# Decoder step on one core: the projections of a head as seven block products instead of two times sixteen matmuls

## Chip, core and metric

The kernel runs on one core of a Trainium2 chip. The metric is the device time of one execution in microseconds (us). Before the change: 1842.98 us, median of 3 runs (1840.84 to 1843.53).

The engines are PE (TensorE: matmuls, with PEld for the loads of its weights), DVE (VectorE), ACT (ScalarE), POOL (GpSimd) and SP, whose queue issues most DMAs. PE reads from SBUF and writes to PSUM, which has 8 banks of 512 fp32 columns; DVE and ACT read both. Everything is fp32.

## What is computed

One layer of a hybrid decoder for 256 prompt tokens and 8 sequences of 4 sample tokens, 288 columns in all (`TOK`), with `D_MODEL` 2048:

```
h    = rms_norm(x, g_mix)
proj = h @ w_in                               # 2048 x (2*1024 + 3*1024 + 1024 + 16)
a_u, a_v, qkv, z, a_dec, b_beta = split(proj)
u = gelu(a_u);  v_a = group_layer_norm(gelu(a_v))
out_a = u * (tril(w_s) v_a + b_s)             # 8 groups of 128 channels
q, k, v = split(silu(causal_conv4(qkv)))
o = gated_delta_rule(l2_norm(q), l2_norm(k), v, g, beta, s0)   # 8 heads of 128 channels
out_b = rms_norm(o) * silu(z)
x = x + concat(out_a, out_b) @ w_out
x = x + hierarchical_moe(rms_norm(x))         # 32 experts, two a token
x = x + (p @ w_ple) * sigmoid(rms_norm(x) @ w_ple_gate);  y = rms_norm(x)
```

For each of 8 heads the projection gives six pieces of 128 channels by 288 tokens: `Q`, `K`, `V` (before the convolution), `VA` and `U` (the two halves of the gated part) and `Z` (the gate of the delta part).

## The kernel before

**Stages.** The prompt and sample rows are normed and turned into `hT` (128 channels x 16 groups x 288 tokens). Then 8 heads follow in a loop on each engine (seven turns and one written out), then the output projection, the routing, 16 pairs of experts, the per-layer gate and the end.

**A piece** is 16 matmuls that sum over the 16 groups of channels: 128 x 128 weights from a ring slot, 288 columns of `hT` (class `Projection`, line 639; each matmul is issued by the helper in line 612). Two PSUM banks alternate. `piece_out` (line 1304) empties a bank on ACT: `Q`, `K`, `V` as two copies each into `raw`, `VA` and `U` with a GELU, `Z` with a SiLU. `piece_mm` counts finished pieces, `piece_ev` emptied ones; a piece may start when the one before the last is emptied. The first four pieces of head 0 are made ahead of the loop (`AHEAD`). In the loop each head therefore computes, one piece after the other, its own `U` and `Z` and then `Q`, `K`, `V`, `VA` of the next head.

**The order of the work** is written out by hand on every engine. PE has a chain of 22 dependent steps in a head; behind each stands `next_head()`, which deals the number of projection matmuls that `FILL` gives for that step (96 in all; `LAST_FILL` for the last head, where 32 remain and matmuls of the output projection follow). The chain on PE: transposes of `VA`, of the state of the convolution (line 615), column sums of the squares of q and k (with `C("ones")`), transposes and products of q, k, v (lines 776 and 780), then six levels of a block inversion with two steps each, the solved rows, and the steps of the state. Beside it DVE does the convolution (lines 1764 and 1768), the clipped differences of decays (1778), the centred rows of `VA` (1783 to 1789), q and k times their norms (1793, 1794), decays and masks (1798 to 1831) and the levels (1841 to 1851). ACT does the SiLU of the convolved rows, squares, norms (`rstd`, a logarithm and an exponential), exponentials, and the copies of the levels; `pieces_out()` on ACT mirrors `next_head()` on PE, step by step, so that a bank is emptied in the step in which its piece is done. ACT and DVE work in the order of their instructions, as does SP, which waits for a piece's matmuls before it loads the next weights into its slot (line 382). A function that needs another table makes ACT load it first (ACT_TABLE_LOAD). POOL does nothing in the heads.

After the loop the ring's slots carry chunks of `w_out`, and, as these are used, the first chunks of the experts.

```
FILL = [15, 9, 12, 9] + [3, 2] * 5 + [2, 2] + [4, 4, 4, 4, 3]     # line 93
last = mm(ps[:, s % 2, 0:TOK], slot(s)[:, k * P:(k + 1) * P], rows[:, k, :], k == 0, k == KT - 1)
```

## Time and profile before

| | |
|---|---|
| median of 3 runs | 1842.98 us |
| the profiled execution | 1846.08 us, span 1844.3 us |
| mean granted clock of TensorE | 0.994 |
| busy: PE, weight loads, DVE, ACT, POOL | 1748.6, 897.5, 538.4, 387.9, 19.5 us |
| read from HBM | 521.58 MB, 289 GB/s over the span |

Busy times are sums over a whole execution with stages of different kinds. The span is from the first to the last instruction; the execution's own time is a little longer. Two times of before are compared best within one kind: run against run, or profile against profile. A matmul of fp32 is two records in the profile, a transpose one. The end of a matmul is modelled, so distances from start to start are used. Times in the rows are us from the start of the span.

### The profile page before, as it was taken

To read this page: it belongs to the slowest core of one execution; us is meant where nothing else is said; L and a number is where in the kernel's file an instruction comes from. 1 tells how busy PE (TensorE), PEld (TensorE's weight loads), DVE (VectorE), ACT (ScalarE), POOL (GpSimd) and SP (SyncE) were. 2 spreads that over 40 slices of the span, in tenths; PEclk is the share of its full clock that TensorE was granted. 3 is DMA by queue.
4 is the path that set the end of the run, shared out by engine and by line. 5 is a ranking of instruction groups with operands and counts; after the bars stand their busy time and mean duration, and the time that the engine had idled before them with its cause. 6 is when DMAs were issued, how large, how long until landed. Compare 5 with 4: busy or idle time off the path is not lost.

```text
span 1844.3 us, 22450 instructions
## 1 busy us (share of the span) xinstructions
PE 1748.6 (95%) x7892; PEld 897.5 (49%) x7892; DVE 538.4 (29%) x1670; ACT 387.9 (21%) x912; POOL 19.5 (1%) x37
## 2 busy tenths in 40 slices
PE   8999999999989999999999999999999989999998
PEld 6777777777765334333333333333333333333443
DVE  3443443543442002123303231223212330322113
ACT  1433542452441113201110001001100111101303
POOL 0000000000000000000000000000000000000000
PEclk9999999999999999999999999999999999999999
DMA  9343442544332824799999999999999999999411
GB/s 296 91 131 100 134 134 82 138 128 113 84 127 89 341 92 174 327 427 427 427 428 427 427 428 427 427 427 428 427 427 428 426 427 425 425 425 379 166 46 52
DMA packets 209630, 522.38 MB, mean 283 GB/s; under 512 B 18800, under 2 KB 139624, under 8 KB 158192
## 3 DMA queue, kind: packets, MB, share of 16 engines
q1 hardware_dynamic: 199328, 516.29, 71.7%
q0 software_dynamic: 2304, 4.86, 0.7%
q10 hardware_dynamic: 7968, 0.83, 0.3%
q8 instruction: 19, 0.31, 0.1%
q14 instruction: 11, 0.09, 0.0%
HBM read 521.58 MB, written 12.28 MB: 289 GB/s over the span
## 4 chain that ended last, share of the span: by engine, by line
PE 74%; DMA 19%; DVE 3%; ACT 2%; issue 1%; SPq 0%; DVEq 0%; ACTq 0%
PE ps L612 70%; DMA ring<-in_w_down_dram 18%; PE ps L615 3%; DVE ring L1768 1%; ACT ring L1263 1%; DVE hb L1895 1%; DMA pp_rows<-hb 1%; PE ps L1117 0%; DVE ring L1764 0%; DMA x<-in_x_prompt_dram 0%; SPq L507 0%; ACT hb L1263 0%; PE ps L780 0%; PE ps L776 0%; DVE mixT L1903 0%
## 5 line engine op out<-in xcount | busy, mean ns | idle before, releaser
L612 PE MATMUL ps<-ring,hT 128*64 128x512 f32 x2048 | 456.2, 596 | 25.9 <-DMA ring<-in_w_up_dram 25.8
L612 PE MATMUL ps<-ring,mixT 128*64 128x512 f32 (+2 forms) x1408 | 366.8, 600 | 37.7 <-DMA ring<-in_w_down_dram 26.6
L612 PE MATMUL ps<-hT,ring 128*128 128x288 f32 x1440 | 384.3, 413 | 0.0
L612 PEld LDWEIGHTS ps<-hT,ring 128*128 128x128 f32 x1440 | 264.5, 192 | 66.6 <-issue 1.9
L612 PEld LDWEIGHTS ps<-ring,hT 128*64 128x64 f32 x2048 | 145.9, 137 | 309.3 <-issue 306.7
L612 PEld LDWEIGHTS ps<-ring,mixT 128*64 128x64 f32 (+2 forms) x1408 | 126.3, 144 | 242.3 <-issue 241.0
L612 PE MATMUL ps<-ring,hb 128*128 128x512 f32 (+2 forms) x448 | 138.5, 551 | 0.0
L612 PE MATMUL ps<-mixT,wpT 128*128 128x512 f32 (+1 forms) x384 | 130.3, 601 | 0.0
L1263 ACT ACTIVATE hT<-ps 128x512 f32<-128x512 f32 (+1 forms) x76 | 37.5, 494 | 330.1 <-PE ps L612 244.4
L612 PEld LDWEIGHTS ps<-ring,hb 128*128 128x128 f32 (+2 forms) x448 | 60.7, 166 | 77.6 <-issue 74.9
L2097 DVE TENSOR_TENSOR x<-x,ps 128x512 f32<-128x512 f32 x128 | 87.7, 687 | 24.2 <-PE ps L612 22.5
L612 PEld LDWEIGHTS ps<-ring 128*128 128x128 f32 (+3 forms) x576 | 82.1, 183 | 24.8 <-issue 5.8
L2046 DVE TENSOR_SCALAR hT<-ps,gJ 128x128 f32<-128x128 f32 x128 | 36.0, 343 | 195.6 <-PE ps L615 195.6
L612 PE MATMUL ps<-ring 128*128 128x128 f32 (+5 forms) x576 | 89.9, 277 | 0.1
L612 PEld LDWEIGHTS ps<-mixT,wpT 128*128 128x128 f32 (+1 forms) x384 | 49.7, 162 | 79.1 <-issue 53.9
L1263 ACT ACTIVATE ring<-ps 128x256 f32<-128x256 f32 (+3 forms) x130 | 36.4, 317 | 198.0 <-PE ps L612 198.0
L2077 DVE COPY mixT<-ps 128x512 f32<-128x512 f32 x16 | 11.1, 692 | 218.3 <-PE ps L612 218.3
L1263 ACT ACTIVATE wpT<-ps 128x288 f32<-128x288 f32 (+2 forms) x19 | 7.2, 384 | 317.7 <-PE ps L1117 313.2
L1263 ACT ACTIVATE mixT<-ps 128x512 f32<-128x512 f32 x32 | 19.1, 597 | 227.4 <-PE ps L612 227.4
L1263 ACT ACT_TABLE_LOAD x47 | 60.3, 1283 | 18.3 <-PE ps L612 16.5
L1263 ACT ACTIVATE hb<-ps 128x288 f32<-128x288 f32 (+2 forms) x75 | 27.9, 376 | 96.9 <-PE ps L612 53.4
L2069 DVE TENSOR_TENSOR mixT<-hT,ps 128x256 f32<-128x256 f32 x16 | 6.7, 421 | 133.3 <-ACT hT L1263 133.3
(256 smaller groups left out, 1115.7 us busy)
## 6 DMA issues: line engine op xcount, KB each, us to landing
ring<-in_w_gate_dram SPq DMA_DIRECT2D x128, 1024.0 KB, 22.5
ring<-in_w_up_dram SPq DMA_DIRECT2D x128, 1024.0 KB, 24.4
ring<-in_w_down_dram SPq DMA_DIRECT2D x128, 1024.0 KB, 21.9
ring<-in_w_in_dram SPq DMA_DIRECT2D x48, 1024.0 KB, 5.5
ring<-in_w_out_dram SPq DMA_DIRECT2D x16, 1024.0 KB, 11.0
ring<-in_w_ple_gate_dram SPq DMA_DIRECT2D x16, 1024.0 KB, 13.3
hb<-in_state_delta_dram SPq DMA_DIRECT2D x8, 512.0 KB, 5.3
out_dram<-hb SPq DMA_DIRECT2D x8, 512.0 KB, 4.0
```

The costliest lines, as they stand in the source:

```text
L612: return pe.matmul(out, lhsT, rhs, start=start, stop=stop)
L615: return pe.transpose(out, in_, C("ident", n, n))
L1263: return act.activation(out, in_, func, **kw)
L1768: last = st(out=acc[:, s, 0:RAW - PAD], in0=raw[:, s, j:j + RAW - PAD], scalar=hcw[:, j, s:s + 1], in1=acc[:, s, 0:RAW - PAD], op0=ALU.mul ...
L1895: last = st(out=Snew[:, b, :], in0=Sold[:, b, :], scalar=eG[:, at:at + 1], in1=ps[:, 3 + b // 2, (b % 2) * P:(b % 2 + 1) * P], op0=ALU.mul ...
L2046: last = ts(xT[:, k, :], ps[:, j, i * P:(i + 1) * P], gJ[:, k:k + 1], None, ALU.mult)
L2069: tt(hx[:, 0], sg[:, 0], up(6), ALU.mult).then_inc(M["h0"], 1)
L2077: cp(yx[:, 512:1024], ps[:, 1, :]).then_inc(M["y_v"], 1)
L2097: tt(xs, xs, ps[:, ((4, 5), (6, 7), (0, 1), (2, 3))[n][t], :], ALU.add).then_inc(M["add"], 1)
```

## The change

The projection of two pieces (a "couple": `U` and `Z`, `Q` and `K`, `VA` and `V`) is computed as one 2 x 2 block product with seven products in place of eight: the weights' two pieces and two halves of the 16 channel groups (`KH` = 8) make four blocks, the two halves of the channel groups and the two halves of the 288 tokens (`HALF` = 144) make four blocks of `hT`. A product is 8 matmuls with 144 columns, so a couple takes 56, a head 168 (`FILL` sums to that) and the last head 56.

- Three sums of blocks of `hT` are formed once on DVE ahead of the loop (`fS1`, `fS2`, `fS4`), and a fourth is written over a block of `hT` right ahead of the first head.
- Four sums of weights a couple are formed by DVE with 1024 columns each (`formed`), two into `fT1` and `fT2`, two over the weights themselves in the ring; twelve a head, at written places in DVE's order.
- ACT empties each product into SBUF (`product_out`), POOL adds the products into `raw`, `vaT`, `uT`, `zs` (`half_sum`, 7 to 9 additions a couple), and ACT does GELU or SiLU on the sums afterwards, in place: `U` and `Z` in the first level, `VA` at the end of the head.
- The sums and the emptied products lie in `x`, which is loaded again by SP in the last head; the residual addition waits for it.
- PE transposes the state of the convolution before the rows of `VA`, with more matmuls in between; `FILL[0]` goes from 15 to 39 matmuls (of half the columns).
- SP loads the two pieces of a couple together once its seven products are done.

The diff, cut to its core; the comments behind `#` that name an engine or a place are added here.

```diff
-FILL = [15, 9, 12, 9] + [3, 2] * 5 + [2, 2] + [4, 4, 4, 4, 3]
+HALF = TOK // 2
+KH = KT // 2
+COUPLES = ((U, Z), (Q, K), (VA, V))
+PRODUCTS = 7
+P1, P2, P6, P5, P7, P3, P4 = range(PRODUCTS)
+FILL = [39, 12, 18, 10] + [5, 4] * 2 + [5, 3] + [5, 4] + [5, 3] + [4, 3] + [7, 7, 7, 7, 5]
+FILL.append(HEAD_PRODUCTS * KH - sum(FILL))
-LAST_FILL = [8, 3, 6, 5] + [3, 2] * 2 + [2, 1] * 4 + [3] * 6
+LAST_FILL = [14, 5, 11, 9, 5, 4, 5, 3] + [2, 1] * 4 + [3] * 6
...
+            class Products:
...
+                    if j == P1:
+                        for s in COUPLES[i]:
+                            pe.wait_ge(ring_in[s], snap(h * 16 + (32 if i else 16)))
+                    pe.wait_ge(prod_a, snap(h * HEAD_PRODUCTS + (HEAD_PRODUCTS + max(0, PRODUCTS * i + j - 1))))
+                    if j == P6:
+                        formed(2)
+                    if j == P7:
+                        formed(3)
+                    if j == P4:
+                        formed(4)
...
+                        weights, rows = {
+                            P1: (w_half(first, 0), hT[:, 0:KH, 0:HALF]), P2: (w_half(first, 1), hT[:, KH:, 0:HALF]),
+                            P6: (fT2, fS2), P7: (w_half(second, 0), hT[:, 0:KH, HALF:]), P5: (fT1, fS1),
+                            P3: (w_half(second, 1), fS4), P4: (w_half(first, 0), hT[:, KH:, HALF:])}[j]
+                        last = mm(ps[:, (PRODUCTS * i + j) % 2, 0:HALF], weights[:, k, :], rows[:, k, :], k == 0, k == KH - 1)
...
-                gemm.go(4)
-                pe.wait_ge(piece_ev, snap(h * PIECES + (VA + 1)))
+                gemm.go(6)
+                pe.wait_ge(E["cs_r"], h1)
+                tr(ps[0:81, 4, 0:P], cs[:, :, :].rearrange("p s c -> p (s c)"), P).then_inc(E["in_T"], 1)
+                gemm.go(8)
+                pe.wait_ge(act_r, snap(h * 3 + 3))
...
-                next_head(4)
+                next_head(14)
...
+                def product_out(i, j):                       # ACT
+                    n = PRODUCTS * i + j
+                    act.wait_ge(piece_mm, snap(h * HEAD_PRODUCTS + (AHEAD + n + 1)))
+                    if j == P1:
+                        act.wait_ge(prod_p, snap(h * HEAD_PRODUCTS + (HEAD_PRODUCTS + PRODUCTS * i)))
+                    f(product[j], ps[:, n % 2, 0:HALF]).then_inc(prod_a, 1)
                 def pieces_out():
+                    dealt = FILL if fill else LAST_FILL
+                    if step[0] == product_step(dealt, 0, P4) + 2:
+                        act.wait_ge(prod_p, snap(h * HEAD_PRODUCTS + (HEAD_PRODUCTS + PRODUCTS)))
+                        f(uT, uT, ACT.Gelu_apprx_tanh).then_inc(act_r, 1)
+                        f(zs, zs, ACT.Silu).then_inc(act_r, 1)
+                    for i in range(3 if fill else 1):
+                        for j in range(PRODUCTS):
+                            if product_step(dealt, i, j) == step[0] and (step[0], i, j) != (0, 0, P5):
+                                product_out(i, j)
...
                 f(sq[:, :, :], qkvT[:, 0:2, :], ACT.Square).then_inc(E["sq_r"], 1)
+                if fill:
+                    product_out(0, P5)
...
+                evicted(P2)                                  # POOL, a couple
+                half_sum(first, 0, product[P1], product[P2]).then_inc(prod_p, 1)
+                evicted(P6)
+                pool.tensor_tensor(product[P6], product[P1], product[P6], ALU.add).then_inc(prod_p, 1)
+                evicted(P7)
+                summed(2)
+                pool.tensor_tensor(product[P7], product[P6], product[P7], ALU.add).then_inc(prod_p, 1)
+                evicted(P5)
+                summed(3)
+                half_sum(second, 1, product[P7], product[P5]).then_inc(prod_p, 1)
+                pool.tensor_tensor(product[P6], product[P6], product[P5], ALU.add).then_inc(prod_p, 1)
+                evicted(P3)
+                summed(5)
+                half_sum(second, 0, product[P6], product[P3]).then_inc(prod_p, 1)
+                evicted(P4)
+                half_sum(first, 1, product[P7], product[P4]).then_inc(prod_p, 1)
...
+            def formed(i, n, h1, count):                     # DVE
+                first, second = COUPLES[i]
+                if n == 1:
...
+                    last = tt(fT1, w_half(second, 0), w_half(first, 0), ALU.subtract)
+                elif n == 2:
...
+                    last = tt(fT2, w_half(second, 1), fT1, ALU.subtract)
+                elif n == 3:
+                    last = tt(w_half(second, 0), w_half(second, 1), w_half(second, 0), ALU.subtract)
+                else:
...
+                    last = tt(w_half(first, 0), w_half(first, 1), fT2, ALU.subtract)
...
-                v.wait_ge(piece_ev, snap(h * PIECES + (V + 1)))
+                v.wait_ge(prod_p, snap(h * HEAD_PRODUCTS + (HEAD_PRODUCTS - 1)))
...
+                form(0, 3)                                   # behind the convolution
...
+                form(0, 4)                                   # behind the centred rows
+                form(1, 1)
...
+                form(1, 2)                                   # behind q and k times their norms
...
+                form(1, 3)                                   # ahead of the first level
+                form(1, 4)
...
+                    if lev in (2, 4):
+                        form(2, lev // 2)
...
+                form(2, 3)                                   # behind the levels
+                form(2, 4)
...
+                next_form(1)                                 # of the next head's U and Z
...
+                next_form(2)
```

## Rows read from the trace of the kernel before

**Rows 1.** PE over one head, in order of time: start, length, engine, line, operation, tiles, shapes

```profile
192.82 0.23 PE L615 MATMUL ps<-cst,hb 72*128 72x72 f32 x1
...
195.34 5.50 PE L612 MATMUL ps<-hT,ring 128*128 128x288 f32 x22
201.51 1.24 PE L612 MATMUL ps<-ring,cst 128*128 128x288 f32 x4 [0.67 <-ACT ring L1263]
202.59 4.53 PE L612 MATMUL ps<-hT,ring 128*128 128x288 f32 x18
207.14 0.33 PE L776 MATMUL ps<-cst,ring 128*128 128x128 f32 x1
...
209.40 10.45 PE L612 MATMUL ps<-hT,ring 128*128 128x288 f32 x42
219.69 0.78 PE L612 MATMUL ps<-ring 128*128 128x128 f32 x6
...
259.55 0.23 PE L615 MATMUL ps<-cst,hb 72*128 72x72 f32 x1
```

**Rows 2.** DVE and ACT in the same head, in order of time

```profile
195.07 4.43 DVE L1768 SCALAR_TENSOR_TENSOR ring<-ring,hcw 128x312 f32<-128x312 f32 x9
...
201.33 0.86 DVE L1789 TENSOR_SCALAR hb<-ps,lns 128x128 f32<-128x128 f32 x3
...
203.23 1.28 ACT L1368 ACT_TABLE_LOAD   x1
...
205.45 0.78 ACT L1263 ACTIVATE ring<-ring 128x288 f32<-128x288 f32 x2
206.13 0.28 ACT L1263 ACTIVATE lnq<-lnr,eps 128x3 f32<-128x3 f32 x1
...
206.63 0.45 DVE L1794 TENSOR_TENSOR ring<-ring 128x288 f32<-128x288 f32 x1
...
207.96 0.41 ACT L1263 ACTIVATE hb<-ps 128x288 f32<-128x288 f32 x1
...
211.08 0.46 DVE L1798 TENSOR_TENSOR ring<-ring 128x288 f32<-128x288 f32 x1 [3.99 <-ACT ring L1263]
...
242.09 0.41 DVE L1843 TENSOR_TENSOR ring<-ring,ps 128x256 f32<-128x256 f32 x1
```

**Rows 3.** PE in an expert pair: matmuls with 128 columns, each with new weights

```profile
889.60 0.65 PE L615 MATMUL ps<-cst,hT 128*128 128x128 f32 x4
890.09 1.14 PE L615 MATMUL ps<-cst,mixT 128*128 128x128 f32 x8
```

**Rows 4.** Groups by line and shape: count | busy us, mean ns | idle before

```profile
L1644 DVE TENSOR_TENSOR hT<-mixT,ring 128x1152 f32<-128x1152 f32 x4 | 5.2, 1351 | 0.0
L605 POOL TENSOR_TENSOR passed<-zero_p 1x2 f32<-1x2 f32 x15 | 2.8, 185 | 828.9 <-DVE slot_row L1966 828.9
L589 POOL DMA_INDIRECT mixT<-h_rows,slot_row x16 | 16.2, 1015 | 8.3 <-issue 7.7 <-POOL passed L596 0.6
L1263 ACT ACTIVATE hb<-ps 128x128 f32<-128x128 f32 x24 | 6.7, 278 | 43.4 <-PE ps L612 28.7 <-PE ps L615 14.8
```

**Rows 5.** DMA issues of the page: count, size, us from issue to landing

```profile
ring<-in_w_in_dram SPq DMA_DIRECT2D x48, 1024.0 KB, 5.5
```

**Rows 6.** DVE ahead of the heads, in order of time

```profile
42.49 0.43 DVE L1650 TENSOR_TENSOR ring<-ps,ring 128x256 f32<-128x256 f32 x1 [7.24 <-PE ps L612]
```

**Rows 7.** PE behind two idle times, in order of time

```profile
742.56 3.50 PE L615 MATMUL ps<-cst,mixT 128*128 128x128 f32 x16 [2.01 <-ACT hb L1263]
...
1004.57 3.65 PE L612 MATMUL ps<-ring,hT 128*64 128x512 f32 x16 [1.23 <-DMA ring<-in_w_up_dram]
```

**Rows 8.** Stretches: busy us of each engine, granted clock of PE, DMA share, GB/s

```profile
742.00:744.00 2.00, 1.44 (x8) 1.45 (x9) 0.46 (x2) 1.59 (x2) 0.00 (x0) 0.73 0.58 194
744.00:746.00 2.00, 2.00 (x11) 1.67 (x10) 1.42 (x6) 1.14 (x4) 0.00 (x0) 0.50 0.30 73
...
1003.00:1005.00 2.00, 0.77 (x4) 0.23 (x4) 0.00 (x0) 0.00 (x0) 0.00 (x0) 1.00 0.97 410
```

More of the change, by code:

```diff
@@ L266, in trunk, with w_half @@
         CTs = w(SAMPLE)
+        held = Carve((x[:, :, :].rearrange("p t d -> p (t d)"), 3 * D_MODEL))
+        fS1, fS2, fS4 = (held(KH, HALF) for _ in range(3))
+        fT1, fT2 = (held(KH, P) for _ in range(2))
+        late_products = sb("late_products", [P, 3 * HALF])
+        product = [held(HALF) for _ in range(4)] + [late_products[:, j * HALF:(j + 1) * HALF] for j in range(3)]
+        def w_half(s, hi):
+            return slot(s).rearrange("p (k n) -> p k n", k=KT)[:, KH * hi:KH * hi + KH, :]
         gb_rows = nc.dram_tensor("gb_rows", (HEADS, 2 * TOK), F32).ap()
@@ L423, in out_chunk, with head @@
                              w_out[:, 4 * kk:4 * kk + 4, q * 512:(q + 1) * 512]).then_inc(ring_in[c % SLOTS], 16)
-            def head(h, pieces, inputs):
+            def head(h, couples, inputs):
                 snap = (lambda v: v) if isinstance(h, int) else sp.snap
@@ L447, in head @@
                     sp.dma_start(cv_s[:, bass.ds(c[s], P)], csT[27 * s + PAD:27 * (s + 1), :]).then_inc(E["cs_st"], 16)
-                piece(0)
-                piece(1)
+                couple(0)
                 sp.wait_ge(E["vn_r"], h1)
@@ L584, in _ @@
+            with pool.Fori(0, HEADS - 1) as h:
+                for i in range(3):
+                    couple(h, i, pool.snap)
+            couple(HEADS - 1, 0, lambda a: a)
             pool.wait_ge(M["h2_st"], 16 * 3)
@@ L740, in head @@
                 h1 = snap(h + 1)
-                gemm = Projection([((AHEAD + i) % PIECES, snap(h * 16 + 16 * (1 + (AHEAD + i) // PIECES)),
-                                    snap(h * PIECES + (AHEAD + i - 1))) for i in range(PIECES if fill else PIECES - AHEAD)])
+                gemm = Products(h, snap, 3 if fill else 1)
                 step = [0]
@@ L1693, in _ @@
             scaled(3)
-            for s in range(1, FIRST_SCALED):
+            piece_scaled(1)
+            v.wait_ge(norm["h_out"], 4)
+            seq(lambda: tt(fS1, hT[:, 0:KH, HALF:], hT[:, KH:, HALF:], ALU.add),
+                lambda: tt(fS2, fS1, hT[:, 0:KH, 0:HALF], ALU.subtract),
+                lambda: tt(fS4, hT[:, KH:, 0:HALF], fS2, ALU.subtract))
+            def formed(i, n, h1, count):
+                first, second = COUPLES[i]
+                if n == 1:
+                    for s in COUPLES[i]:
+                        v.wait_ge(ring_in[s], h1)
+                    last = tt(fT1, w_half(second, 0), w_half(first, 0), ALU.subtract)
+                elif n == 2:
+                    v.wait_ge(form_r, count(1))
+                    last = tt(fT2, w_half(second, 1), fT1, ALU.subtract)
+                elif n == 3:
+                    last = tt(w_half(second, 0), w_half(second, 1), w_half(second, 0), ALU.subtract)
+                else:
+                    v.wait_ge(form_r, count(2))
+                    last = tt(w_half(first, 0), w_half(first, 1), fT2, ALU.subtract)
+                last.then_inc(form_r, 1)
+            formed(0, 1, 16, lambda n: n)
+            formed(0, 2, 16, lambda n: n)
+            for s in range(2, FIRST_SCALED):
                 piece_scaled(s)
@@ L1897, in head @@
                 last.then_inc(E["Sn_r"], 1)
[L1898 removed]
+                v.wait_ge(act_r, snap(h * 3 + 5))
                 v.wait_ge(E["osq_r"], h1)
```

146 lines of the change are left out of this document (103 added, 43 removed).

## The prediction

> **What bounds the kernel now.** I read the page's busy shares first, then the table by stretch, then the instructions in order of time of one head on PE and on DVE and ACT, then the waits. PE is busy nearly throughout; the heads take about 530 us of the span, one after the other. The head that starts at 192.82 ends at 259.55, so 66.7 us each [rows 1]. In it the reader is to see that PE runs from one dependent step to the next with matmuls of projections as filling between, and that its one visible idle time is 0.67 us, before the column sums at 201.51, which wait for ACT's squares [rows 1]. So the price of filling is a price on the path, as long as no wait ends later than the filling does.
>
> After the heads, the expert stage waits for its weights: PE idles 1.23 us before one chunk while the 16 DMA engines are at a share of 0.97 [rows 7, 8]. Those loads are released by ring slots that the output projection frees, so the whole rest moves with the end of the heads, and what a head gains or loses counts in full.
>
> **The change, part by part.**
>
> *The filling itself.* Before: 6 pieces of 16 matmuls, 96 a head. One matmul is two records; 42 records start at 209.40 and end where the next work starts, 219.69, so 0.245 us a record, 0.49 a matmul, 47.0 us a head [rows 1]. After: 21 products of 8, 168 matmuls with 144 columns, each with its own weight load. No row has this shape. Half of 0.245 is 0.1225 a record; 128 columns with fresh weights follow each other at 0.49/4 = 0.1225 (889.60 to 890.09) [rows 3], so at worst 0.1225 x 144/128 = 0.138. I take 0.125, near the lower end, because the 0.1225 of the shorter matmul looks like the pace of the weight load, which the longer one then covers: 0.25 a matmul, 42.0 us a head, **5.0 us less**. Before the last head 7 heads deal a full set.
>
> *The first part of a head, up to the transposes of q and k.* Here DVE and ACT set the end, not the filling. In the row head the convolution ends at 199.50, 6.7 us after the head's start; the centred rows of v end at 202.19, 2.7 later; ACT squares them, loads a table (1.28), and has the norms at 206.23, 4.0 later; DVE has q and k at 207.08 [rows 2]; PE transposes at 207.14, 14.3 after the start [rows 1]. The change puts one sum of weights (1024 columns) between the convolution and the next DVE work. A 1152-column operation of two tensors takes 1.35 us and the next starts 1.31 later [rows 4], so 1.2. The chain: 6.9 (PE's filling behind the last norm is 11 x 0.25 = 2.75 for 6 x 0.49 = 2.94, which brings the start 0.2 nearer) + 1.2 + 2.7 + 4.0 = 14.8 for the norms. Then ACT still does the norms of v (0.3 and 0.1) and only then empties the fifth product (0.29, between the 0.278 of 128 columns and the 0.41 of 288 [rows 2, 4]): 15.5. PE has two PSUM banks for products, and the seventh may not start before the fifth is emptied. PE reaches that point after 48 matmuls and 1.6 us of other work (1.08 of column sums from 201.51 to 202.59, and of the 2.52 before 195.34 what 4 x 0.49 leaves, some 0.5 [rows 1]): 1.6 + 48 x 0.25 = 13.6. So **PE idles about 1.9 us in every head**, then deals 3 more matmuls, and transposes at 16.3: 2.0 later than now. The 39 matmuls of the first step do cover what they are meant to cover: 0.5 + 39 x 0.25 = 10.3, against squares that are ready at 6.9 + 1.3 (the SiLU's table load, now behind the third product's emptying) + 2.0 (199.50 to 201.51) = 10.2, so the 0.67 us are gone and the loss is next door.
>
> *From the transposes to the first level.* Now 21 matmuls in 10.3 us, then 28 in 7.0: 3.3 less, and the level starts 1.3 earlier. Does DVE keep up? Now it starts that step at 211.08, 18.3 after the head's start, after 3.99 us of waiting for ACT, which does a GELU (207.96) between two table loads first [rows 2], and PE still comes last: 219.69 has no wait [rows 1]. The GELU and its loads leave this place, so DVE can start after q, k and one more sum, 14.8 + 0.05 + 0.8 + 1.2 = 16.9, earlier than now by more than PE is; nothing is late here.
>
> *Levels to the end.* 51 matmuls become 89: 25.0 becomes 22.3, 2.7 less. Two new waits. In the first level ACT does the GELU and the SiLU that were in two other places: two table loads and two passes, 2 x (1.28 + 0.41) = 3.4 us [rows 2], behind its copy for the levels (0.4), and only then it empties the tenth product (0.3): 4.1. PE wants that bank after 9 matmuls and three short steps, about 3.5: a wait of 0.6. Before the solved rows are used, PE now starts 0.05 after DVE's subtraction at 242.09 ends [rows 2]; 7 matmuls (1.75) stand there for 4 (1.96), so 0.3 of wait. Net 1.8 less.
>
> *Sums of weights elsewhere.* Twelve a head, 14.4 us on DVE. Two follow the centred rows while ACT makes the norms (2.4 in an idle time of 4.0); the rest stand before or in the levels and behind them, where DVE waits for PE. Without that cover a sum costs its 1.2.
>
> *Sums of products on POOL.* 24 additions a head, each of 144 columns or less. POOL's only additions so far have 2 columns, 0.185 us; its longest instruction takes 1.0 [rows 4]. I take 0.5, nearer to the addition. They wait for ACT and hold PE up nowhere: the sixth of the last couple's products, which v's last half needs, is done 8 x 0.25 = 2.0 before the head starts, and DVE wants it about 1.2 after the start. Whether an addition on POOL slows DVE beside it no row shows. Two fall into the chain above (during the convolution and at the first sum): between 0 and 2 x 1.0 a head; I take 0.5.
>
> *Loads, queue, x.* SP now issues two pieces at a time, when all seven products of a couple are done; in its queue these waits stand before stores (of v's rows, of the state), but are over by then (matmul 56 in the third step, 112 in the fourth level). A piece lands in 5.5 us [rows 5] and is wanted some 25 us later: nothing. x is overwritten and loaded again in the last head, three loads, some 16 us beside the 30 to the output projection: nothing, and 16 if it came late.
>
> *Before the heads.* Three sums of rows (3.9) and two of weights (2.4) stand in a DVE idle time of 7.24 [rows 6]; a last difference of 1152 columns (1.3) comes right ahead of the first head on DVE, is not covered, and puts that head's chain back.
>
> *TensorE's clock.* This is the part that decides. After 2.01 us of idle PE at 742.56 the granted clock goes to 0.73 and 0.50 (1.2 GHz) [rows 7, 8]: 0.27 x 2 + 0.5 x 2 = 1.5 us lost. After 1.23 us at 1004.57 it stays at 1.00 (2.4 GHz). A stall of 1.9 + 0.5 lies above the one case that fell, and one case is no rule: I count four heads of the seven, at 1.5 each; at none and at all seven the sum is 6.0 lower and 4.5 higher. The page "TensorE: Matmul & The Clock Gate" of the Trainium skill (Part 1, the HAM clock gate) says that idleness puts the array to half rate and that the moment at which the chip looks is not tied to the kernel. The trace agrees (2.01 us, 0.50), and by it a stall of this length would cost the clock in some heads and not in others.
>
> **Sum.** A head: +2.0 - 3.3 - 1.8 + 0.5 = -2.6. Six of them -15.6; the first -1.3 (its chain starts 1.3 later); the last, which waits there anyway, +1.4 for the chain, +0.5, 37 x 0.25 - 21 x 0.49 = -1.0, so +0.9; clock 4 x 1.5 = +6.0. Together -10.0. The profiled execution took 1846.1 (span 1844.3), so 1836.1 there; that execution lies 3.1 above the median of 1842.98, and against the median it is **1833**.
>
> **Rivals.**
>
> *The clock holds and POOL doesn't disturb.* For it: the stall is close to the 2.01, and 1.23 did nothing. Against: 2.01 did. Then -10.0 - 6.0 - 3.5 = -19.5: 1823.5.
>
> *POOL's additions hold DVE up (slower).* Place: the convolution and the first sum, where DVE runs without a gap into the chain that PE waits for. Price: at 1.0 for each of the two, 2.0 instead of 0.5, +1.5 x 7 = 10.5, and a stall of 3.9 drops the clock in all seven heads, +4.5: 1848. It decides from about 1.3 us a head in all, 0.8 more than I count: 0.8 x 7 + 4.5 eats the 10.0. For it: DVE's stretch there has no gap. Against: the likelier 0.5 us of an addition. The skill's page "SBUF — State Buffer" (section "SBUF: two separate sides") says that POOL and a DVE instruction with two SBUF inputs take a shared port pair in turn, each blocking for a whole instruction. By it the convolution and the sums would pay; no run so far shows it, as POOL adds nothing in the heads. "GPSIMD Engine Reference" (3.1) gives about 2.6 cycles an element, by which an addition of 144 columns is an estimate of 0.3 us and its start: two of them would then add some 0.8 a head, and the sum would be 1835.
>
> *A 144-column matmul pays for its weight load.* At 0.138 a record, 0.276 a matmul: 120 matmuls behind the stall x 0.026 = 3.1 a head, +22; the 48 before it only fill the stall, which falls to 0.7, so no clock is lost, -6: 1849. Half way, at 0.131, 1837. For: the 0.1225 at 128 columns. Against: 0.245 at 288 has next to nothing on top of its columns.
>
> **How the numbers follow.** My case 0.48, with a range of its own from 1823 to 1842; the clock rival 0.20; the POOL rival 0.18; the matmul rival 0.14. 0.2%, about what a measurement of this kernel can tell from no change, is 3.7 us: below 1839.3 is faster, above 1846.7 slower. Faster: 0.38 of mine, 0.20, and 0.04 of the matmul's = 0.62. Between: 0.08 of mine, 0.05 of POOL's, 0.05 of the matmul's = 0.18. Slower: the rest, 0.20. The range from 1814 (the clock rival, 120 x 0.005 x 7 = 4 less with matmuls at 0.245, and some 6 for a stall that is a us shorter than I make it) to 1850 leaves out some 2 in 10.
>
> **What would show it.** Right: PE idle of 1.5 to 3 us in each head ahead of the first couple's seventh product, ended by ACT's emptying of the fifth; no idle at the column sums; a granted clock of 0.5 behind some of these; 144-column matmuls starting 0.25 apart; heads of 64 to 66 us. Wrong: no such idle, or matmuls at 0.27 and more, or DVE's convolution clearly longer than 5.4 us (POOL), or a new wait for DVE ahead of the first level, where I see none.

## The result, and the profile after

The changed kernel takes **1831.23 us** (median of 4 runs, 1830.14 to 1831.70); the kernel before takes 1843.20 (1840.84 to 1843.53) beside it. The ratio is 0.9939, 95% interval 0.9927 to 0.9952: 12.0 us faster, where 10.0 was forecast. The profiled execution took 1830.94, span 1829.1.

One head of the changed kernel on PE, in order of time (start, length, engine, line, operation, tiles, shapes, idle time before it with what ended it). The helper of L612 in [rows 1] is now L678, that of L615 is L681; in the kernels of the experiments the same lines stand a few numbers further on.

```profile
186.38 0.23 PE L681 MATMUL ps<-cst,hb 72*128 72x72 f32 x1
186.92 1.74 PE L678 MATMUL ps<-hT,ring 128*128 128x144 f32 x12 [0.32 <-ACT late_products L1371]
...
197.13 1.24 PE L678 MATMUL ps<-ring,cst 128*128 128x288 f32 x4
198.21 0.41 PE L678 MATMUL ps<-hT,ring 128*128 128x144 f32 x2
198.45 2.12 PE L678 MATMUL ps<-x,ring 128*128 128x144 f32 x16
202.53 1.00 PE L678 MATMUL ps<-hT,ring 128*128 128x144 f32 x6 [1.95 <-ACT late_products L1371]
203.36 0.27 PE L884 MATMUL ps<-cst,ring 128*128 128x128 f32 x1
...
205.56 5.41 PE L678 MATMUL ps<-hT,ring 128*128 128x144 f32 x42
210.81 1.88 PE L678 MATMUL ps<-x 128*128 128x144 f32 x14
212.52 0.78 PE L678 MATMUL ps<-ring 128*128 128x128 f32 x6
...
217.61 1.49 PE L678 MATMUL ps<-hT,ring 128*128 128x144 f32 x10 [0.43 <-ACT x L1371]
...
234.57 1.27 PE L678 MATMUL ps<-ring 128*128 128x128 f32 x8 [0.33 <-DVE ring L2020]
...
250.45 0.23 PE L681 MATMUL ps<-cst,hb 72*128 72x72 f32 x1
```

The reader is to see four things. The head takes 64.07 us for 66.7 in [rows 1]. A 144-column record takes (210.81 - 205.56) / 42 = 0.125. The 0.67 us ahead of the column sums are gone (197.13 has no wait). And 1.95 us of idle time stand at 202.53, ahead of the first couple's seventh product, ended by ACT; 0.32, 0.43 and 0.33 are the other waits.

DVE and ACT in the same head, in order of time:

```profile
188.14 0.95 DVE L1935 TENSOR_SCALAR ring<-ring,hcw 128x312 f32<-128x312 f32 x3
189.12 4.57 DVE L1939 SCALAR_TENSOR_TENSOR ring<-ring,hcw 128x312 f32<-128x312 f32 x9
193.62 1.21 DVE L1840 TENSOR_TENSOR ring<-ring 128x1024 f32<-128x1024 f32 x1
194.75 0.71 DVE L1950 TENSOR_SCALAR ring<-ring,hs 128x128 f32<-128x128 f32 x2
...
196.91 0.86 DVE L1961 TENSOR_SCALAR hb<-ps,lns 128x128 f32<-128x128 f32 x3
...
202.21 0.45 DVE L1968 TENSOR_TENSOR ring<-ring 128x288 f32<-128x288 f32 x1
202.57 1.52 DVE L1838 TENSOR_TENSOR x<-ring,x 128x1024 f32<-128x1024 f32 x1
```

```profile
193.85 1.28 ACT L1371 ACT_TABLE_LOAD   x1
...
197.80 0.31 ACT L1371 ACTIVATE hb<-hb 128x128 f32<-128x128 f32 x1 [0.54 <-DVE hb L1961]
...
201.02 0.78 ACT L1371 ACTIVATE ring<-ring 128x288 f32<-128x288 f32 x2
...
202.12 0.45 ACT L1371 ACTIVATE late_products<-ps 128x144 f32<-128x144 f32 x2
```

This is the chain that the prediction wrote down against [rows 2]: convolution, one sum of weights (1.21), centred rows of v until 197.77, squares, norms until 201.80, and only then the emptying of the fifth and sixth products at 202.12.

Stretches of 2 us behind the stall of two heads (busy us of PE, weight loads, DVE, ACT, POOL, then the granted clock, DMA share, GB/s):

```profile
136.00:138.00 2.00, 1.12 (x5) 1.12 (x6) 1.81 (x3) 1.97 (x10) 1.02 (x2) 0.78 0.00 0
138.00:140.00 2.00, 2.00 (x16) 1.27 (x15) 2.00 (x4) 0.10 (x1) 1.86 (x3) 0.50 0.00 0
...
202.00:204.00 2.00, 1.48 (x14) 1.31 (x18) 2.00 (x3) 1.73 (x8) 1.38 (x2) 1.00 0.00 0
204.00:206.00 2.00, 2.00 (x18) 1.32 (x17) 2.00 (x5) 0.34 (x2) 1.60 (x3) 1.00 0.00 0
```

The same stall of 1.95 us is followed by half the clock (1.2 GHz) in one head and by the whole in the next. The heads start at 54.72, 120.73, 186.38, 250.45, 316.11, 380.19, 445.83 and 509.91: 65.65 us with a fall, 64.07 without, three falls in the six heads after the first. The first, 66.01, is taken up further below.

For the experiments one table cuts each profile into three stretches: what lies ahead of the first head, the first seven heads, and all from the last head's start to the end of the span (us, starts from PE's first transpose of a head; the last column is the median of the runs). A row of stretches is one execution, the profiled one.

| kernel | ahead | 7 heads | rest | median |
|---|---|---|---|---|
| before | 57.3 | 469.1 | 1317.9 | 1843.2 |
| before, again | 54.9 | 468.3 | 1319.5 | 1841.9 |
| changed | 54.7 | 455.2 | 1319.2 | 1831.2 |
| changed, again | 57.4 | 453.8 | 1319.2 | 1832.1 |
| 7 more matmuls in the stall | 57.8 | 450.8 | 1321.2 | 1831.7 |
| 6 more | 55.6 | 450.4 | 1322.9 | 1829.8 |
| sum moved | 55.2 | 445.8 | 1317.1 | 1820.2 |
| table early | 55.9 | 455.2 | 1317.6 | 1830.5 |
| both arms | 55.5 | 444.7 | 1317.0 | 1818.4 |
| third bank | 55.5 | 446.6 | 1320.6 | 1824.5 |
| both arms, third bank | 57.7 | 440.2 | 1315.2 | 1814.9 |
| 8 more additions on POOL | 56.2 | 468.8 | 1319.0 | 1846.0 |
| rows first | 54.7 | 433.5 | 1314.1 | 1806.2 |
| more banks | 54.8 | 430.6 | 1314.4 | 1803.4 |

### The profile page after: what moved, and what is told of

It reads as the page before. It is cut to its first block, busy times and chain, and to the rows that moved or that the text cites. A ratio compares the mean times of both kernels' runs of the same rounds, so it can differ in the third digit from the quotient of the medians.

```text
span 1829.1 us, 25635 instructions
## 1 busy us (share of the span) xinstructions
PE 1713.6 (94%) x8948; PEld 938.3 (51%) x8948; DVE 662.7 (36%) x1762; ACT 406.1 (22%) x1019; POOL 132.9 (7%) x213
## 4 chain that ended last, share of the span: by engine, by line
PE 68%; DMA 20%; DVE 6%; ACT 4%; issue 2%; SPq 0%; DVEq 0%; ACTq 0%
PE ps L678 65%; DMA ring<-in_w_down_dram 19%; PE ps L681 2%; DVE ring L1939 1%; ACT L1371 1%; ACT ring L1371 1%; DVE hb L2078 1%; ACT hb L1371 1%; DMA pp_rows<-hb 1%; ACT L1497 1%; DVE ring L1840 0%; PE ps L1225 0%; DVE ring L1950 0%; DVE ring L1935 0%; SPq L524 0%
## 5 line engine op out<-in xcount | busy, mean ns | idle before, releaser
L678 PE MATMUL ps<-ring,hT 128*64 128x512 f32 x2048 | 456.1, 596 | 26.3 <-DMA ring<-in_w_up_dram 26.3
L678 PE MATMUL ps<-ring,mixT 128*64 128x512 f32 (+2 forms) x1408 | 366.7, 600 | 37.2 <-DMA ring<-in_w_down_dram 26.6
L678 PEld LDWEIGHTS ps<-ring,hT 128*64 128x64 f32 x2048 | 145.9, 137 | 309.7 <-issue 307.1
L678 PEld LDWEIGHTS ps<-ring,mixT 128*64 128x64 f32 (+2 forms) x1408 | 126.3, 144 | 241.5 <-issue 241.0
L678 PE MATMUL ps<-hT,ring 128*128 128x144 f32 (+1 forms) x1440 | 211.6, 295 | 19.1 <-ACT late_products L1371 16.1
L678 PEld LDWEIGHTS ps<-hT,ring 128*128 128x128 f32 x1440 | 190.4, 193 | 27.8 <-issue 21.1
L678 PE MATMUL ps<-ring,hb 128*128 128x512 f32 (+2 forms) x448 | 138.5, 551 | 0.0
L678 PE MATMUL ps<-mixT,wpT 128*128 128x512 f32 (+1 forms) x384 | 130.3, 601 | 0.0
L678 PE MATMUL ps<-x 128*128 128x144 f32 x704 | 100.0, 293 | 0.0
L678 PEld LDWEIGHTS ps<-ring,hb 128*128 128x128 f32 (+2 forms) x448 | 60.2, 166 | 76.9 <-issue 74.9
L678 PE MATMUL ps<-ring 128*128 128x128 f32 (+5 forms) x576 | 91.6, 281 | 2.3 <-DVE ring L2020 2.3
L678 PEld LDWEIGHTS ps<-x 128*128 128x128 f32 x704 | 90.9, 192 | 2.4 <-issue 1.6
L678 PEld LDWEIGHTS ps<-mixT,wpT 128*128 128x128 f32 (+1 forms) x384 | 49.8, 162 | 79.0 <-issue 53.9
L678 PEld LDWEIGHTS ps<-ring 128*128 128x128 f32 (+3 forms) x576 | 76.8, 186 | 15.9 <-issue 6.1
```

Of the source, the lines that this page charges most:

```text
L678: return pe.matmul(out, lhsT, rhs, start=start, stop=stop)
```

## The experiments

The diffs are cut to their core, the comments behind `#` are added, and the waits that go with a moved operation or bank are left out.

### What lies ahead of the heads differs from execution to execution

Both kernels once more, without an edit.

> The kernel before the change, unchanged, for a second profile. In the first one the execution was 3.1 us over the median of the runs, and up to the loop its PE was 3.0 us later than in the profile of the changed kernel at the same instructions (22.79 for 19.76), with x landing 0.9 later and the clock at half there. Theory (that lateness is an accident of an execution, none of the kernel): the eight heads up to the last one's start take 469.1 us again, within 0.3; the first head's start may lie anywhere between 54.5 and 58 us; the time between 1840 and 1846. Rival (it belongs to the kernel): a first head at 57.3 again and 1846.

> The changed kernel, unchanged, for a second profile and for times on this chip. Theory (the clock falls where a stall of 1.95 us meets the moment that counts, so in some heads and not in others): heads of 64.08 or of 65.65 us and nothing between, two to four of the second kind; the median within 1.5 us of 1831.2.

Measured: before 1841.90 (8 runs; ratio to the other runs of before 0.9997, 0.9987 to 1.0007), changed 1832.14 (5 runs; 0.9938, 0.9924 to 0.9951). The first head of the kernel before now starts at 54.88, that of the changed one at 57.44: the 2.6 us between the two first profiles have changed sides and belong to neither kernel. The seven heads repeat within 0.8 us before; that is more than the 0.3 expected, and all of it in the first head (67.91 for 68.73). In the changed kernel they repeat within 1.4: two falls of the clock for three, heads of 64.07 and 65.64 and nothing between.

What follows: the gain lies in the heads (13.9 and 14.5 us in the two pairs of profiles), so the change that was forecast for the profile could be set against the median. That the 3.1 by which the profiled execution of before lay over its median was made ahead of the heads is shown for 2.4 of it at most (57.3 for 54.9): the second profiled execution, with its early first head, still took 1844.45, 2.55 over its median.

### The stall and the clock

```diff
                         if k == 0:
+                            if (i, j) == (0, P4) and self.couples == 3:
+                                for _ in range(7):                     # 6 in the second run
+                                    mm(ps[:, 5, 0:HALF], C("ones"), hT[:, 0, 0:HALF])
                             self.ready(i, j)
```

> The changed kernel with 7 more matmuls of 144 columns on PE in each of the first seven heads, right ahead of the first couple's seventh product, where PE stands idle for 1.95 us; their product goes to a PSUM bank that is free there and is read by nobody. Theory (the stall costs twice: its own 1.95 us, and the granted clock behind it in the heads at 136, 266 and 396 us): PE still starts the seventh product at the same distance from the head's start, the idle there falls to about 0.2 us, the clock stays at 1.00 through all seven heads, every head takes 64.1 us instead of 64.1 and 65.7 in turn: three times 1.57 less, 4.7 us, so 1826.5 us, and about 1823 if the first head's is a fall too. Rival (the fall has another cause, such as the sums of columns or the short transposes around it): the clock falls in three heads as before, 1831.

PE in the head that starts at 188.20 in this kernel:

```profile
200.28 2.12 PE L678 MATMUL ps<-x,ring 128*128 128x144 f32 x16
202.24 1.88 PE L678 MATMUL ps<-hT,cst 128*128 128x144 f32 x14
204.35 1.00 PE L678 MATMUL ps<-hT,ring 128*128 128x144 f32 x6 [0.24 <-ACT late_products L1374]
```

The 14 added records fill the stall, the seventh product starts 16.15 us after the head's start as before, and the granted clock stays at 1.00 behind it in every head. The six heads after the first take 64.07 each (the first, whose clock is at 0.50 as it begins, 66.35): the seven take 4.4 us less than in the first profile of the changed kernel. So the falls are this stall's doing. Yet the median was 1831.65 (ratio 0.9941, 0.9927 to 0.9954), no gain at all. Hence the second run, with 6:

> As the run with 7 more matmuls ahead of the seventh product, with 6. In that run all seven heads took 64.07 us at a clock of 1.00, 4.4 us less up to the last head's start than in the profile of the changed kernel, but its median was that of the changed kernel; its profile had 2 us more in the routing and 3 us more before the heads. Theory (these two are accidents of an execution): an idle time of 0.48, heads of 64.07 again, and the median lies between 1826 and 1829. Rival (what the clock gives in the heads is taken back elsewhere whenever PE was busy there): the median is 1831 again, and its profile again shows a first head that starts 2 to 3 us late or a routing that is longer by 1.4 or more.

Measured: 1829.75 (0.9920, 0.9906 to 0.9933), the six heads again at 64.07 without a fall, the seven 4.8 us less, and 3.7 more in the rest (its profiled execution, 1830.67, is the longest of the five). Two rows of the routing, PE of the changed kernel and then PE of this one, show 1.5 of it:

```profile
727.09 3.40 PE L681 MATMUL ps<-cst,mixT 128*128 128x128 f32 x16 [1.86 <-ACT hb L1371]
```

```profile
725.60 3.69 PE L681 MATMUL ps<-cst,mixT 128*128 128x128 f32 x16 [3.39 <-ACT hb L1374]
```

PE waits there for ACT, and ACT, here in the kernel with 6, for the stores of a staging tile:

```profile
721.97 1.23 ACT L1374 ACTIVATE hb<-ps 128x512 f32<-128x512 f32 x2 [3.40 <-DMA pp_rows<-hb]
```

It is 3.39 and, in the run with 7, 3.31, for 1.86 to 2.23 in the four plain profiles (both kernels, twice each, without an edit). The other 2.1 stand where its clock is lower: 0.9 in the last head, whose start lies 194.13 us ahead of the routing's first transposes for 193.20, and 1.2 behind the routing's wait (23.68 for 22.47 us up to the same row; the clock is at 0.50 from 728 to 730 and at 0.58 from 730 to 732, for 0.50 and 0.74 in the changed kernel). Twelve microseconds of the last head, 8 us behind its start, in the changed kernel and then with 6, with a granted clock of 0.72 and of 0.50:

```profile
518.00:530.00 12.00, 8.58 (x40) 6.56 (x41) 7.18 (x26) 7.43 (x25) 0.54 (x1) 0.72 0.56 214
```

```profile
514.00:526.00 12.00, 9.34 (x35) 6.71 (x36) 6.51 (x24) 6.74 (x23) 0.54 (x1) 0.50 0.55 212
```

The forecast for the heads held twice; the one for the time failed in the first and was missed by 0.75 in the second, whose profile shows the sign that its rival named, a routing that is longer by 1.4 or more. What the clock costs in the heads, 1.57 us a fall, is shown; that the whole time gets it back is not. Why the routing waits longer in just these two is open.

### Two arms of one chain

The norms need both DVE's centred rows and ACT's own work before them. Each of these two strands is called an arm; the later one sets the norms. The third sum of U and Z goes to the end of the head before; ACT's table for the SiLU is loaded at the head's start.

```diff
-                form(0, 3)
                 v.wait_ge(E["gb_ld"], snap(h * 16 + 16))
...
                 next_form(2)
+                next_form(3)
```

```diff
+                act.preload_act_table_set("silu_and_others")
                 act.wait_ge(E["in_T"], snap(h * 3 + 2))
```

> The changed kernel with one of the twelve sums of weights moved: the third of U and Z, which stands between the convolution and the clipped differences of the decays, is done at the end of the head before, behind the other two that already stand there (and once ahead of the loop). Theory (two arms lead to the norms: DVE's with this sum, and ACT's, whose SiLU, squares and a product's emptying end 0.54 us before the centred rows come): the chain gets shorter by 0.5 us only, the stall ahead of the seventh product falls from 1.95 to 1.4 us, heads of 63.5 us: 3.8 us less in seven, 0.5 in the last; with the clock falling in three heads as now 1827, with none 1822. Rival 1 (DVE's arm alone sets the norms): the whole 1.13 us of each head, a stall of 0.8, no fall of the clock: 1817.5. Rival 2 (the sum isn't covered at the head's end and comes back there): 1831.

> The changed kernel with ACT's table for the SiLU loaded at the start of a head, ahead of the copy of the convolution's state, so that the load of 1.28 us behind the convolution is gone. Theory (DVE's centred rows come last at ACT's squares): ACT is done earlier and waits 1.8 us there instead of 0.54, PE's stall stays at 1.95, the time within 1.5 us of 1831. Rival (ACT's arm sets the norms): 1.28 us a head and the clock's falls: 1816.

> The moved sum of weights and the early table load together. Theory of two arms: now the whole 1.13 us of the sum comes off the chain, the norms end 1.13 us earlier, PE's stall ahead of the seventh product is 0.8 us, the clock holds in all heads, heads of 62.95 us: 8 us in seven heads, 1.1 in the last, 4.7 of the clock, 1817.5 us. If only one arm counts, it comes out as the better one of the two alone.

Measured: the sum alone 1820.23 (0.9883, 0.9868 to 0.9898), the table alone 1830.53 (0.9940, 0.9926 to 0.9953), both 1818.38 (0.9866, 0.9850 to 0.9881; forecast 1817.5). ACT's first square of v's centred rows, with the sum moved and then with both:

```profile
194.66 0.30 ACT L1371 ACTIVATE hb<-hb 128x128 f32<-128x128 f32 x1
```

```profile
195.13 0.31 ACT L1371 ACTIVATE hb<-hb 128x128 f32<-128x128 f32 x1 [0.87 <-DVE hb L1962]
```

With the sum moved ACT no longer waits for DVE: its own arm has become the last. With the table loaded early as well it waits again. Two arms, as the theory had it, but nearer to each other than I reckoned: heads of 64.07, 63.43 (forecast 63.5) and 63.11 (62.95), stalls of 1.95, 1.29 and 1.20 (1.4 and 0.8). PE ahead of the seventh product with the sum moved:

```profile
199.37 1.00 PE L678 MATMUL ps<-hT,ring 128*128 128x144 f32 x6 [1.29 <-ACT late_products L1371]
```

With the sum alone the clock falls in no head, so this run came out below its band of 1822 to 1827: 9.4 us of heads, of which 4.7 are the falls. With the table alone the heads stay at 64.08 and 65.65, the seventh product starts 16.15 us after a head's start as before, and three of the six heads have a fall; the stall there is 2.17 us, not the 1.95 that was expected.

### A third bank

The fifth product of the first couple goes to a PSUM bank that is free at that time, and the seventh waits for another one.

```diff
-                    f(product[j], ps[:, n % 2, 0:HALF]).then_inc(prod_a, 1)
+                    f(product[j], bank(n, fill)).then_inc(prod_a, 1)
...
+        def bank(n, loop):
+            b = n % 2 if n < P7 or not loop else 5 if n == P7 else (n - 1) % 2
+            return ps[:, b, 0:HALF]
```

> The changed kernel with a third PSUM bank for the products: the fifth product of the first couple goes to a bank that is free between the end of a head and the transposes of q and k, the later ones shift by one, so that the seventh no longer waits for the emptying of the fifth, the first of a head no longer for that of the last one of the head before (0.32 us), nor the tenth for the eighth (0.43 us). Theory: PE deals all 51 matmuls of the first two steps without a stall, 14.6 us after the head's start, and then waits for q and k, which DVE has at 16.3: an idle time of 1.7 us at another place; the transposes start 0.64 earlier and the levels another 0.43: heads of 63.0 us where the clock holds. With as many falls of the clock as now (three of 1.57 us) 1823.6, with none 1819. Rival (the bank alone set the step; with it the stall is gone): 1.95 + 0.32 + 0.43 a head and no fall: 1807.

> The moved sum, the early table and the third bank together. In the run with both arms shortened q and k are ready 15.2 us after the head's start; PE would be through with its 51 matmuls at 14.5. Theory: 0.7 us of idle time ahead of the transposes of q and k, none before; the transposes start 0.7 earlier than with the arms alone, the levels another 0.43: heads of 62.0 us for 63.1, no fall of the clock, 1810 us. Rival (the levels then wait for DVE, whose sums of weights stand ahead of them): heads of 62.6 and more, 1814.

Measured: 1824.50 (0.9895, 0.9880 to 0.9909; forecast 1819 without a fall) and, with both arms, 1814.86 (0.9849, 0.9836 to 0.9863; forecast 1810). PE with the third bank alone, around the transposes of q and k:

```profile
198.38 0.90 PE L682 MATMUL ps<-hT,ring 128*128 128x144 f32 x6
200.89 0.30 PE L891 MATMUL ps<-cst,ring 128*128 128x128 f32 x1 [1.61 <-DVE ring L1975]
...
215.17 1.49 PE L682 MATMUL ps<-hT,ring 128*128 128x144 f32 x10 [0.43 <-ACT x L1378]
```

The bank takes the stall away and the chain puts it back at the next step, 1.61 us, as the theory said. Heads are 63.52 for the 63.0 expected: the 0.43 in the first level stays, since I moved only the fifth product and that wait is between the tenth and the twelfth; in the run with both arms for the same reason 62.59 for 62.0, with 0.74 of idle time ahead of the transposes for 0.7. The half microsecond a head makes 3.6 of the 5.5 by which the first time was missed and 4.1 of the 4.9 of the second. A new thing is that no head falls in clock behind 1.61 us.

### What POOL's additions cost DVE

```diff
+                if i == 0:                           # POOL, ahead of the first couple's sums
+                    pool.wait_ge(E["st_in"], h1)
+                    for k in range(8):
+                        pool.wait_ge(spare_r, snap(h * 8 + (k + 1)))
+                        pool.tensor_tensor(spare[:, :], fS1[:, k % KH, :], fS2[:, k % KH, :], ALU.add).then_inc(spare_r, 1)
```

> The changed kernel with 8 more additions of 144 columns on POOL in each head, from the start of the convolution on, into a tile of their own; their result is not used. Theory, from the rows of the changed kernel (9 operations of the convolution 4.57 us with two additions beside them for 4.43 without, the additions themselves drawn out from 0.5 to 1.27): POOL is the one that waits; DVE pays 0.07 an addition, 0.6 us a head, the additions take about 1 each; stall of 2.5 us, a fall of the clock in five heads rather than three: 1838. Rival (the two engines take turns and DVE loses the whole 0.5 of each addition): 4 us a head more, the stall at 6: 1866. Rival (no effect on DVE): 1831.

Measured: 1845.96 (ratio to before 1.0024, 1.0015 to 1.0033), 14.7 more than the changed kernel; in the table 13.6 of it in the heads. The convolution on DVE and the additions, in the head that starts at 258.67:

```profile
260.43 1.74 DVE L1943 TENSOR_SCALAR ring<-ring,hcw 128x312 f32<-128x312 f32 x3
262.20 5.74 DVE L1947 SCALAR_TENSOR_TENSOR ring<-ring,hcw 128x312 f32<-128x312 f32 x9
```

```profile
260.37 4.94 POOL L636 TENSOR_TENSOR spare<-x 128x144 f32<-128x144 f32 x8 [0.64 <-DVE ring L1936]
```

Without them the same 12 operations take 0.95 and 4.57. So 1.96 us for eight additions, 0.25 each, of a length of 0.6. No theory had it: DVE loses about half of what an addition takes alone (0.49), not nothing and not the whole. In this kernel PE also waits at a place where it did not before, 1.37 us for the sum of weights that follows the convolution, and then 2.25 at the seventh product (2.5 forecast).

The same head also shows what POOL already costs the changed kernel. In both, two differences of the decays follow the sum of weights on DVE; in the changed kernel an addition meets that sum, here none does. POOL in the changed kernel, then DVE here:

```profile
193.91 1.27 POOL L632 TENSOR_TENSOR x<-x 128x144 f32<-128x144 f32 x1 [1.46 <-ACT x L1371]
...
202.47 0.54 POOL L635 TENSOR_TENSOR late_products<-x,late_products 128x144 f32<-128x144 f32 x1 [7.29 <-ACT late_products L1371]
```

```profile
267.87 1.21 DVE L1848 TENSOR_TENSOR ring<-ring 128x1024 f32<-128x1024 f32 x1
269.00 0.47 DVE L1958 TENSOR_SCALAR ring<-ring,hs 128x128 f32<-128x128 f32 x2
```

The sum of 1024 columns takes 1.21 in both, but the two differences behind it take 0.71 in the changed kernel (194.75) for 0.47. And the sum at 202.57, which starts while the addition of 202.47 is running, takes 1.52.

A head without a fall takes 65.8, and in the last six heads the clock falls in four (67.34 to 67.37). The forecast of 1838 failed by the price of an addition, 0.07 for 0.25.

### Two more steps in the direction found

The clipped differences of the decays (1.4 us on DVE) go behind the centred rows; then the twelfth and the seventeenth product get a third bank too.

```diff
-                v.wait_ge(E["gb_ld"], snap(h * 16 + 16))      # and the six differences: moved
...
                 last.then_inc(E["ln_d"], 1)
+                v.wait_ge(E["gb_ld"], snap(h * 16 + 16))
...
-            b = n % 2 if n < P7 or not loop else 5 if n == P7 else (n - 1) % 2
+BANKS = {4: 5, 11: 3, 16: 3}                                  # the others take 0 and 1 in turn
```

> The kernel with the moved sum, the early table and the third bank, and DVE's clipped differences of the decays (1.4 us) done behind the centred rows of v instead of ahead of them. In that kernel PE waits 0.74 us for q and k in each head. Theory (DVE's arm is the longer one by 0.87 us: ACT waits that long for the centred rows): the norms come 0.9 earlier, the wait goes, heads of 61.85 for 62.59, 5.2 us in seven: 1809.5. Rival (the differences are then late for ACT's exponentials and DVE for the first level): no gain, 1815, with a new wait ahead of the first level.

> The kernel of the run before, with two more products in a third bank that is free at their time: the twelfth, which waits 0.43 us in the first level until ACT, busy with the GELU, the SiLU and their tables, has emptied the tenth, and the seventeenth, which keeps the two banks' alternation even over a head. Theory: the 0.43 goes, heads of 61.4, 3 us less: 1806.5. Rival (ACT is late for the next step instead): heads of 61.8, 1809.5.

Measured: 1806.21 (0.9799, 0.9786 to 0.9813) and **1803.42** (0.9781, 0.9768 to 0.9795), heads of 61.66 and 60.97. PE of the first of the two, with no wait left between the filling and the transposes of q and k:

```profile
253.39 2.12 PE L682 MATMUL ps<-x,ring 128*128 128x144 f32 x16
255.35 0.90 PE L682 MATMUL ps<-hT,ring 128*128 128x144 f32 x6
256.09 0.27 PE L891 MATMUL ps<-cst,ring 128*128 128x128 f32 x1
```

Both came out some 3 us better than forecast, but the second only carries on the lead of the first: by itself it gave 2.8 for 3.0. In the first, against the kernel with both arms and the third bank, the heads give 6.7 of the 8.65 in the medians (5.2 forecast) and the rest of the span 1.1 (1314.1 for 1315.2): the last head has the same chain, and its transposes of q and k come 14.1 us after its start for 14.8. Against the changed kernel the rest is 5.1 shorter: 2.8 up to the routing's first transposes (190.36 us from the last head's start for 193.20), 0.35 in the routing's wait (1.50 for 1.86) and 1.5 behind it, where the clock falls in the changed kernel's profile and not in this one (21.01 us up to the same row for 22.47). Five moves that add no arithmetic beat the changed kernel by 27.8 us and the kernel before by 39.8.

## Why the prediction was right, and where it was off

The head that starts at 186.38 against [rows 1], step by step (us, change against before):

| step | forecast | measured |
|---|---|---|
| start to transposes of q and k (with POOL's 0.5) | +2.5 | 203.36 - 186.38 - 14.32 = +2.66 |
| transposes to first level | -3.3 | 9.16 - 12.55 = -3.39 |
| levels to the end | -1.8 | 37.93 - 39.86 = -1.93 |
| a head without a fall | -2.6 | -2.66 |
| a fall of the clock | 1.5, in four heads | 1.57, in three (two in the second profile) |
| first head | -1.3 | -2.7 (second pair -1.7) |
| from the last head to the routing's first transposes | +0.9 | 193.20 - 192.01 = +1.2 (second pair 193.21 - 194.83 = -1.6) |

**The price of filling** was right: 0.125 a record, so the matmul rival (0.138, 1849) falls. That rival died on one row; the estimate had been made from two shapes on either side, 288 columns [rows 1] and 128 [rows 3].

**The chain and the stall** were right in kind: PE blocked ahead of the seventh product, released by ACT's emptying of the fifth behind the norms. That the idle time of 1.95 meets "about 1.9" is partly luck. The sum had PE there at 13.6 and the release at 15.5, or 16.0 with POOL's 0.5, so a stall of 1.9, or of 2.4 with POOL, which is the one that the count of falls went by. Measured are 14.2 and 16.15. PE is 0.6 later, 0.32 of it a wait that was not foreseen; the nine operations of the convolution start 2.74 us after the head's start (189.12) for 2.25 in [rows 2], where the sum allowed 0.2, and POOL adds its share. The price of a sum of weights on this path was right: 1.13 us to the next start (194.75 - 193.62) for 1.2. The row that it was taken from was misread by little: the 1152-column operation that starts at 23.39 in the kernel before is followed at 24.66, 1.27 later and not 1.31. The runs with the sum moved and the table early show that the sum of weights between the convolution and the differences is what the change put on the path, and that ACT's arm lies right behind it: taking 1.2 us from DVE's arm alone gives 0.64 a head.

**The small waits** were 0.43 in the first level (0.6 forecast) and 0.33 before the solved rows (0.3). Not foreseen: 0.32 us at a head's start. Twenty-one products over two banks is odd, so the last product of a head and the first of the next share a bank. With the third bank the alternation is even and the wait is gone. On the path it cost nothing, since the stall follows: the nine operations of the convolution start 2.74 us after the head's start with the wait and, in the run with the third bank, 2.75 without it.

**The clock** was the term I called decisive, and the size of a fall was right: 1.57 us for 1.5, in some of the heads. The count was too high by one or two, 1.5 to 3.0 us. The page "TensorE: Matmul & The Clock Gate" of the Trainium skill (Part 1, the HAM clock gate) says that the moment of the look is not tied to the kernel; the trace agrees, with three falls and two in two profiles of one kernel behind equal stalls. The rival "the clock holds" is refuted for the changed kernel; its price, 1823.5, was reached with the sum moved (1820.2), in which no head falls.

**The first head** gained more than the 1.3 that I took. I had counted the difference of `hT` ahead of it in full. In all four plain profiles the clock falls to 0.50 as that head begins (0.50 to 0.71 over the stretch from 56 to 58), so PE deals its first products slowly, and some of DVE's lateness is covered. That this is the whole reason is argued, not shown. The two pairs differ there too: from 60 to 62 the clock is still at 0.50 in the kernel before in the first pair (-2.7) and in the changed kernel in the second (-1.7), and at 1.00 in the other two profiles.

**POOL** came near the 0.5 a head that was counted. Two additions meet the chain, as the sum had it. The nine operations of the convolution take 4.57 for 4.43, so 0.14 for one. The sum of weights keeps its 1.21 beside the other, but the two differences behind it take 0.71 for the 0.47 of the run with eight more additions, where none meets them: 0.24. So 0.38, and the POOL rival (2.0, 1848) falls, though an addition does cost DVE something.

The forecast of 1833 is 1.8 above the median. In the first pair of profiles the first head gave 1.4 more than forecast, the six after it 0.4 more together, the falls cost 1.3 less, and the way to the routing cost 0.3 more: 12.7 for 10.0, of which the medians show 12.0. In the second pair the first head, the clock and above all the way to the routing come out otherwise, by up to 2.8 us a term; so the mechanism and the price of a head are well shown, while that the whole came within 2 us is partly luck.

## What to carry to other kernels

When filling gets cheaper, the chain that it covered comes to light: write the chain's arms down engine by engine, and look which is second, for that is all that the first can give. Two buffers and an odd number of turns make one wait a round; count them, and look whether a longer wait behind covers it, as it did here. Where the clock falls behind a stall in some turns, making the stall shorter or filling it pays twice in that stretch, but only a run tells whether the whole time keeps it.

## What was not expected of the hardware

- In the six heads after the first the clock falls behind idle times of 1.95 us in three and in two (two profiles of one kernel), behind 2.17 in three (table early), behind 2.25, with another 1.37 shortly before, in four (8 more additions), and behind stalls of 1.61, 1.29 and 1.20, in three other kernels, in none. In the routing it falls behind 1.86 (the changed kernel) and not behind 1.98 (the kernel before, second profile): the way from there to the same row takes 22.47 us with the fall and 21.01 without.
- An addition of 144 columns takes 0.49 us on POOL alone and 0.6 beside the short operations of the convolution, of which DVE loses 0.25. When it meets a DVE sum of 1024 columns that is already running (193.91), it takes 1.27 and the sum keeps its 1.21, but DVE loses 0.24 in the operations behind; when the addition starts first (202.47), the sum takes 1.52. The page "SBUF — State Buffer" of the Trainium skill (section "SBUF: two separate sides") has the one that comes first keep the shared ports for a whole instruction. That the addition grows behind the running sum (1.27) and the sum behind the running addition (1.52) fits; that beside the convolution DVE loses half an addition rather than a whole does not show such a lock plainly.
- ACT loads a table ahead of a plain copy behind a GELU and again ahead of the SiLU. Naming the SiLU's table at the first of these places leaves one load where there were two.
